# Decay columns of a gated DeltaNet block spread by a DRAM round trip instead of a matmul with ones

**Trace summary.** How to read it: one execution, slowest core, us unless ns; L and a number is a source line. 1 busy time by engine, 2 the same in 40 slices (tenths; PEclk the granted TensorE clock), 3 DMA queues, 4 the chain that set the end, 5 groups by cost and what they waited for, 6 DMA issues and landing times.

```text
span 925.8 us, 15999 instructions; the slowest of 8 cores (901.5 to 925.8 us)
## 1 busy us (share of the span) xinstructions
PE 828.1 (89%) x6348; PEld 773.9 (84%) x6348; DVE 500.6 (54%) x1294; ACT 410.1 (44%) x758; POOL 378.4 (41%) x200
## 2 busy tenths in 40 slices
PE   3698979999999989977897999999979799999996
PEld 3688879889888989877887888898968699999995
DVE  2668788888989898988857332243032311001103
ACT  5354645445353545435323453345433544344442
POOL 2602020201111020424543546446814588888881
PEclk9798999999999999989898788888879799999998
DMA  8131212121211113426334433434412455566641
GB/s 276 44 92 35 41 49 53 49 53 27 57 37 45 40 50 80 113 60 175 94 105 130 117 91 114 137 118 156 160 46 88 153 189 185 182 184 186 187 149 46
DMA packets 68602, 97.02 MB, mean 105 GB/s; under 512 B 29232, under 2 KB 47792, under 8 KB 68528
## 3 DMA queue, kind: packets, MB, share of 16 engines
q1 hardware_dynamic: 68528, 96.00, 35.0%
HBM read 89.17 MB, written 6.82 MB: 104 GB/s over the span
## 4 chain that ended last, share of the span: by engine, by line
PE 62%; DVE 24%; issue 5%; DMA 4%; ACT 4%; SPq 0%; DVEq 0%; ACTq 0%
PE PS L562 15%; PE PS L563 15%; PE PS L564 15%; DVE tri_terms L1691 3%; DVE k_t L1591 3%; DVE inv L1695 3%; DMA x_mat<-inv 2%; PE PS L579 2%; PE PS L736 2%; PE PS L717 2%; PE PS L765 2%; DVE resid L1603 2%; PE PS L676 2%; PE PS L733 2%; PE PS L748 1%
## 5 line engine op out<-in xcount | busy, mean ns | idle before, releaser
L1420 POOL TENSOR_TENSOR w_lo<-w_raw,w_hi 128x1024 fp32r<-128x1024 f32 x134 | 323.4, 2429 | 211.7 <-ACT w_hi L1062 211.7
L562 PE MATMUL PS<-xt_hi,w_hi 128*128 128x260 f32 (+1 forms) x704 | 220.6, 313 | 0.4 <-ACT z_own L1252 0.4
L563 PE MATMUL PS<-xt_lo,w_hi 128*128 128x260 f32 (+1 forms) x704 | 204.0, 290 | 0.0
L564 PE MATMUL PS<-xt_hi,w_lo 128*128 128x260 f32 (+1 forms) x704 | 203.6, 289 | 0.0
L562 PEld LDWEIGHTS PS<-xt_hi,w_hi 128*128 128x128 f32 x704 | 139.1, 198 | 5.9 <-issue 5.2
L563 PEld LDWEIGHTS PS<-xt_lo,w_hi 128*128 128x128 f32 x704 | 138.9, 197 | 4.1 <-issue 4.1
L1062 ACT ACTIVATE w_hi<-w_raw 128x1024 fp32r<-128x1024 f32 x134 | 136.8, 1049 | 5.9 <-DMA w_raw<-in_w_units 5.9
L564 PEld LDWEIGHTS PS<-xt_hi,w_lo 128*128 128x128 f32 x704 | 138.5, 197 | 0.0
L562 PE MATMUL PS<-mt_hi,w_hi 128*128 128x256 f32 x416 | 119.9, 288 | 1.6 <-DVE mt_lo L1515 1.0
L563 PE MATMUL PS<-mt_lo,w_hi 128*128 128x256 f32 x416 | 119.8, 288 | 0.0
L564 PE MATMUL PS<-mt_hi,w_lo 128*128 128x256 f32 x416 | 119.7, 288 | 0.0
(11 more groups left out here) (245 smaller groups left out, 1616.1 us busy)
## 6 DMA issues: line engine op xcount, KB each, us to landing
w_raw<-in_w_units SPq DMA_DIRECT2D x134, 512.0 KB, 3.5
x_in<-in_x SPq DMA_DIRECT2D x16, 512.0 KB, 4.3
tri<-a_mat SPq DMA_DIRECT2D x16, 256.0 KB, 2.8
x_mat<-inv SPq DMA_DIRECT2D x8, 512.0 KB, 4.6
inv<-x_mat SPq DMA_DIRECT2D x2, 512.0 KB, 6.1
tri<-tri SPq DMA_DIRECT2D x32, 32.0 KB, 2.9
x_in<-in_mem SPq DMA_DIRECT2D x2, 512.0 KB, 4.2
h<-in_x SPq DMA_DIRECT2D x2, 512.0 KB, 8.0
```

The lines of the kernel that those rows point to most:

```text
L562: nc.tensor.matmul(dst, a_hi, b_hi, start=first, stop=False)
L563: nc.tensor.matmul(dst, a_hi, b_lo, start=False, stop=False)
L564: return nc.tensor.matmul(dst, a_lo, b_hi, start=False, stop=last)
L1420: pool.tensor_tensor(w_lo[s][:, :], w_raw[s][:, :], w_hi[s][:, :].bitcast(f32), ALU.subtract).then_inc(S["w_lo"], 1)
```

**Timings so far.**

| | before |
|---|---|
| median of 3 runs | 912.69 us (912.47 to 920.88) |
| profiled execution, core shown (core 7, the slowest) | span 925.8 us |
| spans of the 8 cores in it | 901.5 to 925.8 us |
| PE busy / DVE busy | 828.1 us (89%) / 500.6 us (54%) |
| ACT busy / POOL busy | 410.1 us (44%) / 378.4 us (41%) |
| DMA moved | 97.02 MB |
| chain that ended last | PE 62%, DVE 24%, issue 5%, DMA 4%, ACT 4% |

**Task.**

```python
q, k = l2norm(heads(q)), l2norm(heads(k))
gc = jnp.cumsum(g, axis=-1)
diff = gc[..., :, None] - gc[..., None, :]
decay = jnp.exp(jnp.where(causal, diff, -jnp.inf))
A = jnp.where(strict, jnp.einsum('bhnid,bhnjd->bhnij', k_beta, k) * decay, 0.0)
T = lax.linalg.triangular_solve(eye + A, jnp.broadcast_to(eye, A.shape), left_side=True, lower=True)
# then a scan over chunks, output gate, short convolution, cross-attention, SwiGLU, norms
```

**Change tried.** For each block, the 8 decay columns of `c` (128 tokens x 8) are stored to DRAM, and read back as one row of 1,024 numbers into every partition (`spread`, in the place of `z_mat`). GpSimd overwrites the elements on and above the diagonal with 1e30. ScalarE then takes exp(gc - spread) for one head at a time, with a stride of 8 elements, `gc` as its bias, and no VectorE step before it. The diagonals, the product with ones and the subtraction with clamp are gone for these blocks. The first decay step moves from slot 10 to 11, the Gram product of chunk 0 from slot 11 to 12; chunk 1 stays at 12 and 13. The own tokens' scores (`own_scores`) keep the old way.

```diff
--- before.py
+++ after.py
@@ -111,7 +111,8 @@
 CHAIN_AT = {1: 0, 4: 1, 7: 2, 9: 3, 12: 4, 15: 5}
 TOKENS_AT = {2: ("k", 0), 3: ("v", 0), 4: ("k", 1), 5: ("v", 1)}
 SQUARES_AT, SUMS_AT, ROOTS_AT, SCALES_AT = 5, 6, 7, 8
-DECAY_AT, GRAM_AT = {10: 0, 12: 1}, {11: 0, 13: 1}
+DECAY_AT, GRAM_AT = {11: 0, 12: 1}, {12: 0, 13: 1}
+SPREAD_AT, MASK_AT = 8, 9
 
 STATS_SLOTS = {1: 0, 7: 1}, {1: 0, 2: 1}
 ROWS_SLOTS = {3: 0, 9: 1}, {3: 0, 4: 1}
@@ -188,6 +189,7 @@
         k_dec = [sb(f"k_dec{i}", [P, CPB, NH, P], at=kd_at + i * 4 * K) for i in range(3)]
         v_beta = [sb(f"v_beta{i}", [P, CPB, NH, P], at=vb_at + i * 4 * K) for i in range(3)]
         y_mat = sb("y_mat", [P, CPB, NH, 64], at=y_at)
+        spread = [sb(f"spread{i}", [P, P, CPB * NH], at=z_at + i * 4 * K) for i in range(2)]
         e_mat = [sb(f"e_mat{i}", [P, NH, P], at=e_at + i * 2 * K) for i in range(2)]
         state = sb("state", [P, NH, HD])
         resid = sb("resid", [P, NH, HD])
@@ -270,7 +272,7 @@
                      "ab_full abt_ready abt_full gate_dve gate_act gc_full "
                      "cin_ready conv_first halo_ready conv_step conv_done silu_done "
                      "kt_full vt_full kd_raw v_raw vb_ready ksq_ready kss_ready kln_ready krn_ready "
-                     "kscale kdec_ready diag_ready cb_full em_ready e_ready gram_full a_ready "
+                     "kscale kdec_ready decay_out decay_in decay_cut e_ready gram_full a_ready "
                      "zeros_made zeros_out tri_out tri_in tri_ready inv_zeroed inv_ready tri_step inv_out inv_in y_full y_ready off_full x_ready zt_full z_ready "
                      "ks_full r_ready vn_full vn_ready su_full s_ready "
                      "qt_full qsq_ready qss_ready qdiag_ready qcb_full qem_ready qe_ready qk_full "
@@ -445,6 +447,8 @@
 
         tri_dram = [nc.dram_tensor(f"tri{i}", (NH * CPB * MATRIX,), f32, kind="Internal").ap() for i in range(2)]
         inv_dram = [nc.dram_tensor(f"inv{i}", (NH * CPB * MATRIX,), f32, kind="Internal").ap() for i in range(2)]
+
+        decay_dram = [nc.dram_tensor(f"decay{i}", (P * CPB * NH,), f32, kind="Internal").ap() for i in range(2)]
 
         with nc.Block() as block:
 
@@ -496,6 +500,18 @@
                         sp.dma_start(x_mat[o][:, :, :, :].rearrange("p c h k -> p (c h) k"), matrices(inv_dram[o]))\
                             .then_inc(S["inv_in"], 16)
 
+                def decay_step(b):
+
+                    sp.wait_ge(S["kscale"], 4 * b + 1)
+                    sp.dma_start(decay_dram[b % 2].rearrange("(t x) -> t x", x=CPB * NH), g_blk("c", b))\
+                        .then_inc(S["decay_out"], 16)
+                    sp.wait_ge(S["decay_out"], 16 * (b + 1))
+                    if b >= 2:
+                        sp.wait_ge(S["off_full"], levels_done(b - 2))
+                    sp.dma_start(flat(spread[b % 2][:, :, :]),
+                                 decay_dram[b % 2].rearrange("(o x) -> o x", o=1).broadcast_to([P, P * CPB * NH]))\
+                        .then_inc(S["decay_in"], 16)
+
                 rows(0)
                 for dst, src in ((gain0[:, :], g_mix.broadcast_to([P, D])), (ctab[:, :], consts)):
                     sp.dma_start(dst, src).then_inc(S["tables_in"], 16)
@@ -511,6 +527,8 @@
                     for s in range(SLOTS):
                         if p >= 0 and s in (INV_OUT_AT, INV_IN_AT):
                             tri_step(p, s)
+                        if 0 <= p + 1 < NBLK and s == SPREAD_AT:
+                            decay_step(p + 1)
                         if 0 <= p + 1 < NBLK and (s in TRI_OUT_AT or s in TRI_IN_AT):
                             tri_step(p + 1, s)
                         turn_at = TRANSPOSE_SLOTS[p == FIRST_PERIOD]
@@ -698,20 +716,12 @@
                             last = nc.tensor.transpose(heads(B_MAKE)[:, hd, :], src[:, hd, chunk_cols(c)],
                                                        const("ident"))
                         last.then_inc(S[done], 1)
-                    elif s in DECAY_AT:
-
-                        n = CPB * b + DECAY_AT[s]
-                        pe.wait_ge(S["diag_ready"], n + 1)
+                    elif s in GRAM_AT:
+                        n = CPB * b + GRAM_AT[s]
                         if n % CPB:
                             pe.wait_ge(S["a_ready"], n)
                         else:
                             pe.wait_ge(S["v_raw"], CPB * (b + 1))
-                        nc.tensor.matmul(PS[:, B_MAKE, :], const("ones"),
-                                         flat(z_mat[b % 2][:, DECAY_AT[s], :, :]),
-                                         start=True, stop=True).then_inc(S["cb_full"], 1)
-                    elif s in GRAM_AT:
-                        n = CPB * b + GRAM_AT[s]
-                        pe.wait_ge(S["em_ready"], n + 1)
                         for hd in range(NH):
                             kc = k_t[b % 4][:, hd, chunk_cols(n % CPB)]
                             last = nc.tensor.matmul(heads(B_MAKE)[:, hd, :], kc, kc, start=True, stop=True)
@@ -1187,9 +1197,13 @@
                             .then_inc(S["krn_ready"], 1)
                     if s in DECAY_AT:
                         c = DECAY_AT[s]
-                        act.wait_ge(S["em_ready"], CPB * b + c + 1)
-                        act.activation(flat(e_mat[c][:, :, :]), flat(e_mat[c][:, :, :]), ACT.Exp,
-                                       scale=-1.0).then_inc(S["e_ready"], 1)
+                        act.wait_ge(S["decay_cut"], b + 1)
+                        if b:
+                            act.wait_ge(S["a_ready"], CPB * (b - 1) + c + 1)
+                        for hd in range(NH):
+                            last = act.activation(e_mat[c][:, hd, :], spread[b % 2][:, :, c * NH + hd], ACT.Exp,
+                                                  bias=g_of("gc", CPB * b + c)[:, hd:hd + 1], scale=-1.0)
+                        last.then_inc(S["e_ready"], 1)
 
                 def level_step(b, phase, l):
                     if phase == "turn":
@@ -1439,14 +1453,13 @@
                         pool.wait_ge(S["v_raw"], n + 1)
                         pool.wait_ge(S["gate_dve"], b * GATE_STEPS + GATE["b2"])
                         pool.tensor_tensor(vb, vb, over_tokens(g_of("beta", n)), ALU.mult).then_inc(S["vb_ready"], 1)
+                    if s == MASK_AT:
+
+                        pool.wait_ge(S["decay_in"], 16 * (b + 1))
+                        pool.affine_select(out=spread[b % 2][:, :, :], in_=spread[b % 2][:, :, :],
+                                           pattern=[[-1, P], [0, CPB * NH]], base=0, channel_multiplier=1,
+                                           compare_op=ALU.is_gt, fill=1e30).then_inc(S["decay_cut"], 1)
                     if s == SCALES_AT:
-
-                        pool.wait_ge(S["kscale"], 4 * b + 1)
-                        for c in range(CPB):
-                            pool.tensor_tensor(z_mat[b % 2][:, c, :, :], over_heads(const("ident")),
-                                               over_tokens(g_of("c", CPB * b + c)), ALU.mult)\
-                                .then_inc(S["diag_ready"], 1)
-
                         pool.wait_ge(S["kscale"], 4 * b + 3)
                         kd = k_dec[b % 3][:, :, :, :].rearrange("p c h d -> p (c h) d")
                         pool.wait_ge(S["ksq_ready"], b + 1)
@@ -1643,16 +1656,6 @@
                         dve.wait_ge(S["kscale"], 4 * b + 3)
                         dve.scalar_tensor_tensor(g["w"], g["p"], -1.0, g["egc"], ALU.mult, ALU.mult)\
                             .then_inc(S["kscale"], 1)
-                    if s in DECAY_AT:
-
-                        c = DECAY_AT[s]
-                        n = CPB * b + c
-                        dve.wait_ge(S["cb_full"], n + 1)
-                        for hd in range(NH):
-                            last = dve.scalar_tensor_tensor(e_mat[c][:, hd, :], heads(B_MAKE)[:, hd, :],
-                                                            g_of("gc", n)[:, hd:hd + 1], const("after"),
-                                                            ALU.subtract, ALU.max)
-                        last.then_inc(S["em_ready"], 1)
                     if s in GRAM_AT:
 
                         c = GRAM_AT[s]
```

**Outcome.** Slower: a run takes 0.52% more time than it did.

| | before | after |
|---|---|---|
| median of 20 runs | 912.85 us | 919.12 us |
| ratio | 1 | 1.0052, 95% interval 1.0027 to 1.0077 |
| profiled execution, slowest core | 925.8 us | 917.1 us |
| core 0 in it | 909.4 us | 914.4 us |

The ratio leaves out executions in which some cores ran at a lower granted clock, as cores 2, 3, 6 and 7 did in the profiled execution before, behind the main loop (core 7 at 0.81 from 500 to 640 us, where core 0 had 0.94 and 0.98), so core 0 is the fairer comparison there: 909.4 against 914.4 us.

A forecast was written before the change was run, and what follows sets the result against it. TensorE and VectorE were taken to bound the main loop, so only what both lose counts: 17.6 us of VectorE and 16.3 of TensorE removed, 16 us at most, about two thirds kept, 11 us, giving 901.5 us, between 894 and 914.

The forecast's parts named there:

- the trip should stay hidden: Main loop: store, broadcast read, mask and exponentials give decays at about 294 to 295 us, before slot 12's VectorE work near 299.
- the part of the freed time that turns into waits: Inversion and projection steps, alternating between TensorE and VectorE: some freed time becomes waits, leaving 11 us of 16 us gained.
- Both have room: Main loop: GpSimd and ScalarE can take the added work, being busy 9.87 and 26.01 of 56 us.
- estimated 0.6 us more per chunk: ScalarE, make steps of blocks 0 to 7: extra cost of turning one exponential into four strided ones.
- GpSimd's trade: GpSimd, make steps: two diagonals (2.05 us) exchanged for a mask over the same 1,024 elements.
- The removed work: Make steps, eight blocks: VectorE clamps, 17.6 us, and TensorE ones products, 16.3 us, go away.
- Two thirds: Main loop: share of the 16 us freed that was expected to shorten the kernel, 11 us.
- The way to the other side: Main loop: late trip, ScalarE waits before its mask, copies for TensorE late; about 925 us; slower by over 1%: 0.10.
- The feared 3 to 4 us per period: Main loop, each of eight periods: lateness of ScalarE's copies for TensorE if the trip lands late.

**Why the prediction was wrong.**

The prediction gave 901.5 us, 11 us less than before; the kernel took 919.12 us, a ratio of 1.0052.

**The main cause.** Moving chunk 0's decay step from slot 10 to 11 and its Gram product from slot 11 to 12 took away the cover for a ScalarE copy. With that one line put back and all the rest of the change kept, the kernel took 903.61 us, a ratio of 0.988 and 11.0 us less than before. In slot 11 ScalarE now does four exponentials (1.78 us) and then `xt_hi`, its copy of a PSUM bank; VectorE comes to `xt_lo`, which needs it, without the Gram group (1.1 us) that stood ahead of it. Its wait for the copy went from 0.3 to 14.6 us in six periods (mean of the eight cores) and back to 0.6 with the slots restored. Behind it `a_mat` comes late, and TensorE, whose next product uses the same PSUM bank, waits for it 6.3 us in six periods where it had not waited before; with the slots restored this is 0 again. Moving back the exponentials alone gave a ratio of 0.9946, the Gram product alone 0.9921: the two late steps together make the wait. The length of VectorE's wait is not the price: with the slots left late, but the mask out and the exponentials on neighbouring numbers (decay and mask then missing from the result), the ratio was 0.9835 with 12.5 us of that wait left. So the strided exponentials and the mask carry part of the loss too, and the late slots alone do not make the kernel slower than before. How much of the 1.7% would be left without those two was not measured.

**The step that failed** was "the first Gram product now stands in slot 12 ... so the trip should stay hidden, with about 4 us to spare", taken as if hiding the trip made the move free. The trip did stay hidden: in the block traced the mask ended at 293.23 us and the exponentials began at 297.31, 4.1 us later. But what the moved work stands in front of, and what it had stood in front of before, was not looked at. In the sum, the term that was mis-sized is the part of the freed time that turns into waits: a third of 16.3 us, 5.3 us, was given back by the prediction. An estimate from the traces: TensorE's waits rose from 27.8 to 37.5 us in six periods, 12.9 us over eight, and its clock took 9.8 us more, together 22.7 us against 16.3 us of removed products. That makes the kernel 6.4 us slower; 4.7 us by the ratio was measured. With the slots restored the same estimate gives 4.5 us of waits and no clock, so 11.8 us faster, against 11.0 measured; for the other five edits it is off by 2 to 5 us.

**"Both have room", and ScalarE's "estimated 0.6 us more per chunk".** Mis-sized. Four strided exponentials took 1.78 us (0.54 each) where one of 128x512 took 0.63, so 1.15 us more. Reading neighbouring numbers they took 0.40 each, and that alone gave 1.0% back (0.9955). The Trainium skill, in "ScalarE: Activation LUTs", section "What ACT_TABLE_LOAD costs", gives 280 ns plus 0.833 ns per element for an activation whose bias is a tensor operand; an estimate by it for 128 elements is 0.39 us, and the trace agrees with 0.40 where the numbers are neighbours. Room on average (26.01 of 56 us busy) said nothing of slot 11, where VectorE waits for ScalarE's next instruction.

**GpSimd's trade.** The prediction traded the two diagonals (2.05 us) for the mask, which took 1.99 us, and by duration there is no difference. Both hold up VectorE. Before, two small gate instructions beside the diagonals were long; the like instructions elsewhere took 0.17 us:

```profile
282.74 0.95 DVE L1644 SCALAR_TENSOR_TENSOR gate_w<-gate_p,gate_egc 128x8 f32<-128x8 f32 x1
...
283.81 0.90 DVE L1537 TENSOR_SCALAR gate_t<-gate_t 128x8 f32<-128x8 f32 x1
```

Now one takes 1.00 us on average over the eight cores instead of 0.16. In time held, the mask is no dearer than the diagonals were, but it stands directly ahead of `x_mat`, which TensorE waits for, and leaving it out gave 1.1% (0.9941) and took that wait from 14.0 to 7.6 us in six periods. That GpSimd's instruction and not a transfer is what holds VectorE is shown by that run, which kept the transfers. The Trainium skill says in "SBUF — State Buffer", section "SBUF: two separate sides", that GpSimd shares a port pair with some kinds of VectorE instruction, and that whichever of the two starts first has it for its whole instruction. The trace agrees: the VectorE instruction that began at 291.49 us ended at 293.26, the mask at 293.23.

**The removed work** was read rightly, 17.6 us of VectorE and 16.3 us of TensorE. Two thirds were expected to show, and with the old slots 11.0 us showed. That this is also the predicted number is partly luck: the two thirds were a guess, and the dearer exponentials and the mask's hold on VectorE, neither foreseen, are in the 11.0.

**The way to the other side** had half of the mechanism: ScalarE standing in order before its mask, and its copies late. The copies were late, but not for the trip. With the slots put back ScalarE did wait for the mask, 23.2 us in six periods, and the kernel was at its 903.61 us all the same, because that wait fell where ScalarE had been idle before (5.36 us ahead of its exponential at 293.46 us). The feared 3 to 4 us per period did not come from there.

**TensorE's clock** was not in the sum. Waits in an almost full TensorE stretch cost twice: beside the pause itself, the granted clock fell from 1.00 (2.4 GHz) to 0.50 (1.2 GHz) for about 6 us behind a pause in which TensorE was busy 1.37 of 3.80 us. Over the loop the clock sum (window length times one minus the granted clock) rose from 17.6 to 27.4 us, and fell to 17.6 with the slots put back. By the same estimate as above, 8.4 us of waits and 9.8 us of clock lie between the kernel after and the one with the old slots, 18.2 us against 15.7 measured. In the other five runs the clock sum was 18.5 to 21.4 us and TensorE's waits 30.3 to 35.3 us in six periods. No run changed the clock without changing the waits, so the two shares are estimates.

**What to carry to other kernels.**

When a step moves to another slot, read the timelines of both slots for every in-order engine: what stood ahead of the next handshake and covered it, and what will now stand there. A new wait in idle time need not show (23.2 us of it stood in a kernel 1.2% faster than before), while a move of one slot that uncovered a handshake cost 1.7%. Judge a new wait by what the engine at the limit, here TensorE, waits for in the end. Splitting one activation in four to use a per-partition bias, and reading it with a stride, is to be priced from short strided instructions, 0.54 us here for 128 elements, not from the long one divided by four.

**What the runs showed of the hardware.**

- A read stride of 8 fp32 elements on ScalarE's input cost 0.14 us per 128 elements: 0.54 against 0.40 us, with the same bias operand.
- The broadcast read of 4 KB into 128 partitions landed in 5.3 us, where the broadcast of a gain row had taken 5.4 in the kernel before; the 4 KB store landed in 1.5 us.
- One GpSimd instruction of 1.99 us stretched a VectorE instruction on 128x8 numbers from 0.16 to 1.77 us; in the mean of six periods it took 0.56 to 1.45 us, by core.
- The granted clock stayed at 0.50 (1.2 GHz) for about 6 us after a pause of TensorE, through stretches in which TensorE was busy all the time (2.00 of 2.00 us).
